# Latent keys of a two-layer trunk with the contraction blocks outside, weight units of 576 columns and a rope chunk of two products

## What was changed

The loops are turned: for each of the 16 contraction blocks all four latent chunks and the rope chunk get their products, in five PSUM banks that accumulate together. A weight unit now holds one contraction block, 576 columns (512 latent, 64 rope). The rope weights' low part is put beside their high part as 64 more stationary columns, so that the rope chunk has two products for each block; its lower and upper 64 rows are added afterwards. The inputs are loaded in nine units, the first two of one block. The evictions of the latent banks move behind the end of the whole stage, into the query-latent chunks. The residual's four loads share one semaphore and are waited for together.

```diff
-XK_UNITS, XK_CH = 8, 2
+XK_PARTS = (0, 1, 2, 4, 6, 8, 10, 12, 14, KD)
+XK_UNITS = len(XK_PARTS) - 1
+CKV_W = LORA + ROPE
 SQ_RING = 2
 SQUARES = [("xw", i) for i in range(4)] + [("xs", i) for i in range(2 * TT)]
-SQUARES_AFTER = {7: 2, 9: 2, 11: 1, 13: 1, 16: 1, 18: 1, 25: 1, 26: 1, 29: 1, 31: 1}
-SQUARED_AT_LATENT = {1: 2, 2: 4, 3: 5}
+SQUARES_AFTER = {12: 2, 14: 2, 17: 1, 19: 1, 22: 1, 24: 1, 31: 1, 32: 1, 35: 1, 37: 1}
+SQUARED_AT_KEY = {13: 2, 15: 4}
+SQUARED_AT_CQ = {1: 5, 2: 6}
 SQUARED_AT_GATE = {0: 8, 2: 10, 4: 12}
-XK_AFTER = {0: (0, 1, 2, 3), 1: (4, 5, 6, 7)}
+XK_AFTER = {0: 0, 1: 1, 2: 2, 4: 3, 5: 4, 6: 5, 8: 6, 10: 7, 12: 8}
 EARLY_AFTER = (12, 15, 18, 21, 24, 27)
-XQ_AFTER = {8: (0, 1), 9: (2, 3)}
+XQ_AFTER = {9: (0,), 10: (1,), 11: (2,), 13: (3,)}
+XQ_SPLIT = {10: 0, 11: 1, 12: 2, 14: 3}
+INPUTS = []
+for k in range(KD):
+    if k in XK_PARTS:
+        INPUTS.append(("xk", XK_PARTS.index(k)))
+    if k in XQ_SPLIT:
+        INPUTS.append(("xq", XQ_SPLIT[k]))
+KRX, KRU, KRD = 1, 2, 3
...
-        sq_c, _ = place(at_cq, ("sq_c", [P, 2, S], F32))
+        sq_c, _ = place(at_x, ("sq_c", [P, KL, S], F32))
...
-        s_res = [sem(f"s_res{n}") for n in range(4)]
+        s_res = sem("s_res")
...
         def latent_bank(j):
-            return bank[j % KL]
+            return bank[j]
+
+        rope_bank, sums_bank, tables_bank = bank[KL], bank[5], bank[2:6]
 
         def out_bank(n):
 
+            if n < N_PH:
+                return bank[6 + n % 2]
...
+                width = CKV_W if name == "ckv" else UW
+                sp.dma_start(raw(r, width), io[name][i]).then_inc(ld[plan.slot[r]], 16)
+                if r in XK_AFTER:
+                    n = XK_AFTER[r]
+                    a, b = XK_PARTS[n:n + 2]
+                    sp.dma_start(xk_raw[:, a:b, :], io["xk"][a // 2][:, a % 2 * S:(a % 2 + b - a) * S]
+                                 ).then_inc(ld_b[n], 16)
+                if (name, i) == ("ckv", 5):
+                    sp.dma_start(pos_i[:, :], io["pos"]).then_inc(s_pos, 16)
...
+            for k in range(KD):
+                splits(k + 1)
+                if k in XK_PARTS:
+                    key_input_high(XK_PARTS.index(k))
+                if k == 8:
+                    act.wait_ge(s_cst, 16)
+                    act.wait_ge(s_masks, 16)
+                    copy(ident_bf[:, :], ident)
+                    copy(heads[:, :], cst[:, C_HEAD:C_END])
+                    copy(mask_a[:, :, :], masks_f[:, 0:2 * S].rearrange("p (t s) -> p t s", t=2))
+                    copy(mask_b[:, :], masks_f[:, 2 * S:2 * S + WIN])
+                if k in XQ_SPLIT:
+                    query_input_high(XQ_SPLIT[k])
+                input_squares(SQUARED_AT_KEY.get(k, 0))
+            splits(unit("cq", KL))
...
             def latents_high(j):
 
-                out_ready(N_CKV + j)
+                act.wait_ge(s_used, used(unit("ckv", KD - 1)))
                 copy(c_hi[:, j, :], latent_bank(j)[:, :], gains[:, G_KVA + j:G_KVA + j + 1]).then_inc(s_ch, 1)
-                if j >= 2:
-                    act.wait_ge(s_sum, j - 1)
-                square(sq_c[:, j % 2, :], latent_bank(j)[:, :]).then_inc(s_sqc, 1)
+                square(sq_c[:, j, :], latent_bank(j)[:, :]).then_inc(s_sqc, 1)
+
+            def rotary_halves():
+
+                copy(kr_t1[0:ROPE, :], rope_bank[ROPE:P, :])
+                copy(kr_t1[ROPE:P, :], rope_bank[0:ROPE, :]).then_inc(s_krd, 1)
+
+            def rotary_squares():
+
+                act.wait_ge(s_krd, KRU)
+                square(kr_sq[0:ROPE, :], kr_t2[0:ROPE, :]).then_inc(s_krsq, 1)
...
-                if j:
+                if j == 0:
+                    latents_high(2)
+                    latents_high(3)
+                    rotary_halves()
+                else:
                     latent_queries_high(j - 1)
+                input_squares(SQUARED_AT_CQ.get(j, 0))
                 if j == 1:
+                    rotary_squares()
...
+                if name == "ckv":
+                    rest(low(r)[:, 0:LORA], raw(r, LORA), high(r)[:, 0:LORA])
+                    rest(high(r)[:, CKV_W:CKV_W + ROPE], raw(r, CKV_W)[:, LORA:CKV_W],
+                         high(r)[:, LORA:CKV_W]).then_inc(s_lo, 1)
+                else:
+                    rest(low(r), raw(r, UW), high(r)).then_inc(s_lo, 1)
...
+            def latent_mean():
+                dve.wait_ge(s_sum, KL)
+                nc.vector.tensor_scalar(lat_mean[:, :], sums_bank[:, 0:TT], 1.0 / LORA, None,
+                                        ALU.mult).then_inc(s_lat, 1)
+
+            def rotary_joined():
+
+                dve.wait_ge(s_krd, KRX)
+                nc.vector.tensor_tensor(kr_t2[:, :], rope_bank[:, :], kr_t1[:, :], ALU.add).then_inc(s_krd, 1)
+                dve.wait_ge(s_krd, KRU)
+                nc.vector.tensor_scalar(krg[:, :], kr_t2[:, :], gains[:, G_KR:G_KR + 1], None,
+                                        ALU.mult).then_inc(s_krd, 1)
...
-                if j % 4 == 0:
-                    dve.wait_ge(s_res[j // 4], 16)
+                if j == 0:
+                    dve.wait_ge(s_res, 64)
...
-            def latent_rows(j, first, last):
-
-                for k in range(first, last):
-                    r = unit("ckv", latent_unit(j, k // 8))
-                    if k % 8 == 0:
-                        latent_weights[j] = weights(r)
-                    w_hi, w_lo = latent_weights[j]
-                    cols = slice(k % 8 * P, (k % 8 + 1) * P)
-                    mm = three(latent_bank(j)[:, :], w_hi[:, cols], w_lo[:, cols], xk_hi[:, k, :],
-                               xk_lo[:, k, :], k == 0, k == KD - 1)
-                    if k % 8 == 7:
-                        mm.then_inc(s_used, 1)
-
-            latent_weights = {}
-            for n in range(XK_UNITS):
-                pe.wait_ge(s_xl, n + 1)
-                latent_rows(0, XK_CH * n, XK_CH * n + XK_CH)
-            latent_rows(1, 0, KD)
+            def latent_row(k):
+
+                r = unit("ckv", k)
+                w_hi, w_lo = weights(r)
+                for j in range(KL):
+                    cols = slice(j * P, (j + 1) * P)
+                    three(latent_bank(j)[:, :], w_hi[:, cols], w_lo[:, cols], xk_hi[:, k, :], xk_lo[:, k, :],
+                          k == 0, k == KD - 1)
+                both = w_hi[:, LORA:LORA + P]
+                nc.tensor.matmul(rope_bank[:, :], both, xk_hi[:, k, :], start=k == 0, stop=False)
+                nc.tensor.matmul(rope_bank[:, :], both, xk_lo[:, k, :], start=False,
+                                 stop=k == KD - 1).then_inc(s_used, 1)
+
+            for k in range(KD):
+                if k in XK_PARTS:
+                    pe.wait_ge(s_xl, input_count("xk", XK_PARTS.index(k)))
+                latent_row(k)
+
+            pe.wait_ge(s_xl, len(INPUTS))
             pe.wait_ge(s_cst, 16)
-            latent_sums(0)
-            latent_rows(2, 0, KD)
-            latent_sums(1)
-            latent_rows(3, 0, KD)
-            latent_sums(2)
-            pe.wait_ge(s_sqc, 1)
-            pe.wait_ge(s_pd, 1)
-            latent_rows(KL, 0, KD)
-            latent_sums(3)
-
-            pe.wait_ge(s_xl, XK_UNITS + XQ_UNITS)
             for j in range(KL):
                 window_chunk(N_CQ + j, rows_of("cq", j), inputs)
+                if j < 2:
+                    latent_sums(2 * j)
+                    latent_sums(2 * j + 1)
                 if j == 2:
                     pe.wait_ge(s_lat, 1)
+                    pe.wait_ge(s_cl, KL)
+                    pe.wait_ge(s_krd, KRU)
...
                     pe.wait_ge(s_cqsq, KL)
+                    pe.wait_ge(s_tab, TAB_PARTS)
```

More of the change, by code:

```diff
@@ L106, in head_of, with input_count @@
     return i - i // 3 - 1
+def input_count(name, n):
+    return INPUTS.index((name, n)) + 1
 def queries_after(j):
@@ L112, in queries_after @@
     return range(0) if j < 3 or j == 9 else range(2 * u, 2 * u + 2)
-def latent_unit(j, half):
-    return 2 * j + half
 def rope_freqs(rot):
@@ L140, in __init__ @@
         add = self.add
-        add("ckv", 2 * KL + 2)
+        add("ckv", KD)
         add("cq", 2 * KL)
@@ L308, in trunk @@
         s_xh, s_xl = sem("s_xh"), sem("s_xl")
+        s_cl, s_krd = sem("s_cl"), sem("s_krd")
         s_sum, s_mean, s_pow, s_diag, s_spread, s_rq = (sem(n) for n in (
@@ L336, in trunk @@
         block = ctx.enter_context(nc.Block())
-        N_CKV, N_KR, N_CQ = 0, KL, KL + 1
+        N_CQ = 0
         N_PH = N_CQ + KL
@@ L413, in out_count @@
         def out_count(n):
-            if n <= N_KR:
-                return used(unit("ckv", latent_unit(n - N_CKV, 1)))
             if n < N_PH:
@@ L431, in pa_count @@
         def pa_count(n):
-            return n - KL if n < N_WO else n - KL - KD
+            return n + 1 if n < N_WO else n + 1 - KD
         def pd_count(n):
@@ L454, in end_gate @@
             return split_end("gate", 2 * j + 1)
-        def end_ckv(j):
```

(98 more changed lines are left out.)

## What the kernel has to compute

```python
# D_MODEL 2048, SEQ 512, latents 512 wide, rotary key 64 wide, all float32
def mla_mixer(h, cos, sin, w_in, g_qa, w_q_up, g_kva, w_kv_up, g_qn, g_kn, w_o):
    proj = h @ w_in
    c_q, c_kv, k_rope, gate = jnp.split(
        proj, [MLA_Q_LORA, MLA_Q_LORA + MLA_KV_LORA, MLA_Q_LORA + MLA_KV_LORA + MLA_ROPE], axis=-1)
    q = (rms_norm(c_q, g_qa) @ w_q_up).reshape(B, S, MLA_HEADS, MLA_QK)
    kv = (rms_norm(c_kv, g_kva) @ w_kv_up).reshape(B, S, MLA_HEADS, MLA_NOPE + MLA_V)
    k_nope, v = jnp.split(kv, [MLA_NOPE], axis=-1)
    ...
    o = dense_causal_attention(q, k, v).reshape(B, S, MLA_WIDTH)
    return (o * jax.nn.silu(gate)) @ w_o
```

## Baseline

| | before |
|---|---|
| median of 3 runs | 630.44 us |
| profiled execution, its own time | 629.86 us |
| its span, slowest core | 628.0 us |
| TensorE busy | 600.4 us (96%) |
| VectorE busy | 335.6 us (53%) |
| ScalarE busy | 323.5 us (52%) |
| granted TensorE clock of the 8 cores | 0.982 to 1.000 |
| DMA | 132.48 MB, mean 211 GB/s |
| chain that ended last | PE 85%, DVE 6%, ACT 4%, DMA 2% |

### One profiled run, no edit

The page is one execution under the profiler, slowest core; times in us unless marked ns, Lnnn a source line. Parts: engine busy times, 40 slices in busy tenths (PEclk is TensorE's granted clock), DMA queues, the critical chain, the costliest instruction groups (busy, mean ns, idle before and its releaser), DMA issues.

```text
span 628.0 us, 9103 instructions; the slowest of 8 cores (621.8 to 628.0 us)
## 1 busy us (share of the span) xinstructions
PE 600.4 (96%) x3452; PEld 464.4 (74%) x3452; DVE 335.6 (53%) x628; ACT 323.5 (52%) x633; POOL 164.0 (26%) x193
## 2 busy tenths in 40 slices
PE   2899999999999998999999998999999999999997
PEld 2688899999999876888888887999963333444532
DVE  4744466698789755645645745656620334732111
ACT  5656567887787736655646545657620213332100
POOL 0382000032112462740921912334330112100000
PEclk9999999999999999999999999999999999998888
DMA  8995498966777330203212134799899999999994
GB/s 242 331 314 169 137 297 234 306 206 201 212 213 206 122 115 2 68 0 102 68 38 97 34 79 127 217 299 306 267 323 337 338 310 313 351 338 314 343 329 132
DMA packets 36940, 132.48 MB, mean 211 GB/s; under 512 B 4128, under 2 KB 4384, under 8 KB 36896
## 3 DMA queue, kind: packets, MB, share of 16 engines
q1 hardware_dynamic: 36896, 131.89, 67.2%
HBM read 131.35 MB, written 0.52 MB: 210 GB/s over the span
## 4 chain that ended last, share of the span: by engine, by line
PE 85%; DVE 6%; ACT 4%; DMA 2%; issue 1%; SPq 1%; DVEq 0%; ACTq 0%
PE bank L1685 21%; PE bank L2047 13%; PE bank L1689 10%; PE bank L1706 8%; PE bank L1708 7%; PE bank L1707 7%; PE bank L2032 4%; DMA xk_raw<-in_xk 2%; PE bank L2036 2%; PE bank L1948 2%; PE bank L1907 1%; DVE kr_l L1118 1%; DVE k_lo L1118 1%; PE bank L1910 1%; ACT k_hi L709 1%
## 5 line engine op out<-in xcount | busy, mean ns | idle before, releaser
L1118 DVE TENSOR_TENSOR low_a<-raw_a,high_a 128x1024 fp32r<-128x1024 f32 x104 | 133.2, 1298 | 60.8 <-ACT high_a L709 59.9
L709 ACT ACTIVATE high_a<-raw_a 128x1024 fp32r<-128x1024 f32 x110 | 114.1, 1056 | 38.0 <-DMA raw_a<-in_wo 22.2
L1685 PE MATMUL bank<-xq,high_a 128*128 128x384 f32 x320 | 93.7, 361 | 0.0
L1689 PE MATMUL bank<-xq,low_a 128*128 128x192 f32 x320 | 77.5, 252 | 0.0
L1685 PE MATMUL bank<-qn,high_a 128*128 128x384 f32 x256 | 74.5, 361 | 0.2
L1689 PE MATMUL bank<-qn,low_a 128*128 128x192 f32 x256 | 62.1, 252 | 1.0 <-DVE qn L1118 1.0
L1689 PEld LDWEIGHTS bank<-xq,low_a 128*128 128x128 f32 x320 | 60.9, 191 | 0.0
L1685 PEld LDWEIGHTS bank<-xq,high_a 128*128 128x128 f32 x320 | 59.7, 188 | 0.2 <-issue 0.2
L604 POOL TENSOR_TENSOR q_sql<-q_sq,q_sqh 128x192 fp32r<-128x192 f32 x24 | 18.8, 784 | 127.8 <-ACT q_sqh L714 127.8
L1706 PE MATMUL bank<-high_a,c_hi 128*128 128x512 f32 x128 | 50.8, 397 | 1.1 <-DVE kr_l L1118 1.0
L1708 PE MATMUL bank<-high_a,c_lo 128*128 128x512 f32 x128 | 50.0, 391 | 0.0
(11 more groups left out here) (276 smaller groups left out, 1199.3 us busy)
## 6 DMA issues: line engine op xcount, KB each, us to landing
raw_c<-in_bin SPq DMA_DIRECT2D x34, 512.0 KB, 9.5
raw_a<-in_gate SPq DMA_DIRECT2D x32, 512.0 KB, 4.5
raw_a<-in_wo SPq DMA_DIRECT2D x32, 512.0 KB, 6.4
raw_b<-in_bin SPq DMA_DIRECT2D x30, 512.0 KB, 9.4
raw_c<-in_wob SPq DMA_DIRECT2D x20, 512.0 KB, 18.2
raw_a<-in_qup SPq DMA_DIRECT2D x12, 512.0 KB, 4.6
raw_b<-in_wob SPq DMA_DIRECT2D x12, 512.0 KB, 18.8
raw_a<-in_ckv SPq DMA_DIRECT2D x10, 512.0 KB, 12.0
```

The source lines that it names most:

```text
L709: return nc.scalar.activation(dst, src, ACT.Copy)
L1118: return nc.vector.tensor_tensor(dst, src, high.bitcast(F32), ALU.subtract)
L1685: return nc.tensor.matmul(dst[:, 0:2 * WIN].rearrange("p (a w) -> p a w", a=2), w_hi[:, cols], both, start=first, stop=last)
L1689: return nc.tensor.matmul(dst[:, 0:WIN], w_lo[:, cols], highs, start=False, stop=False)
```

## Forecast, written ahead of the run

TensorE was taken to set the first stage's time once its operands are split, with everything later following it. 8.4 us gained less 1.4 us of new waits made 7.0 us, so 623.4 us, range 620.5 to 627.5 us.

## Timing with the edit

The kernel now needs 1.3% more time.

| | before | after |
|---|---|---|
| median | 630.73 us (4 runs, 629.93 to 651.88) | 639.07 us (4 runs, 636.31 to 640.54) |
| ratio after / before | | 1.0131, 95% interval 1.0087 to 1.0176 |
| span, slowest core of the profiled run | 628.0 us | 637.6 us |
| TensorE busy in it | 600.4 us | 596.9 us |
| PE's share of the chain | 85% | 73% |

The kernel became 1.3% slower where 1.1% faster was forecast. Some executions of these kernels have one die or both at a lower clock from end to end (of those in the table the one of 651.88 us); they are in none of the ratios, nor in the medians given for the experiments.

The account below looks back on a forecast made before the run.

Parts of the forecast that it names:

- The gain: First stage, the shared latent keys: earlier start, no hole and fewer rope products together save 8.4 us, all on the path.
- an earlier start: First stage: TensorE starts near 8.5 us in place of 11.65 us, 3.1 us earlier, as the first pair is smaller.
- a hole: First stage: TensorE's early stand of 1.57 us, for a late low half of an input chunk, goes; 1.6 us saved.
- the third rope product left out: Rope chunk of the first stage: two products per block in place of three, 16 x 0.23 = 3.7 us saved.
- The supply kept ahead: First stage: 262 KB of inputs now feed 14 products, 3.2 us of TensorE, not 0.7 us, so loads keep ahead.
- 1.4 us of new waits: Query-latent chunks: moved latent evictions, two input squares holding the DMA queue, and waits for tables cost 1.4 us.
- The strongest way to slower: Input squares between query-latent chunks hold the queue, gate units come over 8 us late: about 632 us; slower given 0.04.
- Everything later follows TensorE: After the first stage: all later work and buffers follow TensorE, so the net gain of 7.0 us lasts.
- Waiting for all of the residual's loads at once: Residual loads: one wait for all of them together was expected to cost nothing.

## Looking back

### Why the prediction was wrong

**The main cause.** The kernel lost 1.3% because two squares of the inputs, the fifth and the sixth, of about 1.05 us each on ScalarE, were moved from ahead of the query-latent chunks to the ends of the second and third. Their two buffers are filled by the same in-order DMA queue as the weights, so the last query-latent unit (cq) and the gate units were issued only after them: the queue stood 16.4 and 9.6 us for these two, and TensorE then waited 8.8 us for the weights, on the slowest core. With these two squares alone put one or two chunks earlier, the changed kernel took 0.9953 of the time before, where it had taken 1.0131; with them alone moved late in the old kernel, that took 1.0217.

**The gain, about right.** The forecast said 8.4 us: 3.1 for an earlier start, 1.6 for a hole, 3.7 for the third rope product left out. The start moved from 11.1 to 7.8 us (medians over the cores), 3.3 us. The supply kept ahead as forecast: from the first product to the end of the stage TensorE waited 0.3 us on one core, and the profile lists no wait on the others. The hole had been 1.57 us on the core that the forecast was read from, but about 0.9 us in the median over the cores. The next stage begins 12.5 us earlier, of which 3.2 us (four groups of square sums at 0.79 us) are only moved: 9.3 us. That is 1.4 us more than the three terms give with these medians (3.3, 0.9 and 3.7 us), and what makes up the rest was not traced. With no square held by the queue (ten of twelve square loads left out) the whole kernel took 0.9880, a gain of 7.5 us of 627.1, so the gain of this stage reaches the end.

**The step that failed: "1.4 us of new waits".** The forecast named the right place and mechanism, input squares that hold up the queue between query-latent chunks, and made the term about eleven times too small. It measured 15.8 us, the difference between the changed kernel and the one with ten square loads left out: 1.0131 less 0.9880 is 0.0251 of 630 us. (In the profiled executions, by the medians over the cores, TensorE lost 18.6 us between 60 and 212 us in the one and 0.5 us in the other.) Of these the two late squares are 11.2 us (1.0131 less 0.9953); alone in the old kernel they cost 13.6 us (0.0217 of 627.1). In the other 4.6 us the first four squares, which held the queue from 38.4 to 46.4 us and from 49.2 to 57.6 us, and the bandwidth of the loads were not told apart. The figure of 1.4 us came from two readings in the old kernel, ScalarE's wait of 2.07 us for a gate unit and the tables that came out just as TensorE reached them. The wait for tables did come, but it was 0.8 us on the slowest core and at most 1.7 us on any. The wait that the new order would make in the queue was not followed. It could have been: the last cq unit stands behind the seventh square load, which waits for the fifth square, which ScalarE does only after evicting the second chunk; so the unit is issued a whole chunk after its slot is free, and the second gate unit another chunk later.

**The strongest way to slower, right in kind, too small and too unlikely.** The forecast had this: gate units over 8 us late behind the squares, 632 us, with a chance of 0.04. They did come late for this reason. The last cq unit and the second gate unit, each held behind one square, cost 8.8 us of idle TensorE on the slowest core, and its clock fell besides.

**The clock, left out.** No term stood for it. Behind two of the waits on the slowest core the granted clock was 0.59 to 0.73 for 10 us or more, up to 8.6 us of loss in all between 60 and 120 us. In the kernel with ten square loads left out it was 1.00 in the same stretch on all eight cores, with 7 us more of ScalarE's work than in the old kernel, so neither steady work nor the evictions alone lowered it.

**The rest.** "Everything later follows TensorE" held: the lag of 9.3 us at the end of the gates was 8.8 us at the last projection. The evictions that moved cost little by themselves: with every one of them in place and the queue free TensorE didn't wait for them. Waiting for all of the residual's loads at once, put at no cost, was not tried apart; in no trace does VectorE's addition of the residual stand waiting for a load.

**What stays open.** Whether the 3.3 us between the kernel whose square loads go out later and the one without ten of them are bandwidth or order. Issuing the square loads from another engine's queue, so that weights never stand behind them, was not tried.

### What to carry to other kernels

A queue that issues in program order turns each buffer wait in it into a wait for all loads behind it. When work off the path is moved, follow who frees its buffer, what load waits for that buffer, and what stands behind this load; a square of 1 us, on an engine with time to spare, held weights for 16 us. The sum of the queue's waits is a poor measure: with the two squares early it still waited 31.1 us for squares on the slowest core, and that kernel was faster than the old one, whose queue had waited 12.0 us. And count a hole in TensorE with the low clock that may follow it.

### What the runs showed of the hardware

A wait of TensorE was sometimes followed by a stretch at lower clock as dear as itself: after 2.65 us of waiting up to 68.38 us the clock averaged 0.59 and then 0.73 for 10 us, at most (0.41 + 0.27) x 5 = 3.4 us of full-clock work. A wait of 2.55 us that ended at 90.36 us was not: the clock stayed 1.00 up to 98 us. The length of a single wait did not tell which. What followed the waits differed: behind the first came 16 square sums, products of a single column, and behind the second products of 384 and 192 columns.

The clock also fell with no wait ahead. In the changed kernel with the two squares early, one core had TensorE busy for all but 0.13 us of 62 to 74 us, came to the same 16 one-column sums at 67.34 us, and was granted 0.86, 0.50 and 0.79 in the next three stretches of 2 us. With ten square loads left out, the same sums lowered it on no core. Between 60 and 120 us it fell on all eight cores of the changed kernel, on six with the two squares early, on one with the square loads later too, and on none with the ten loads left out or in the old kernel.
